# Expert 0's token list from a product of its own, and its up products in plain fp32

## The diff under test

- Routing: while the last tiles are placed, one-hot rows are made of expert 0's ranks alone (`first_hot`), and eight products with a column of token numbers (`first_val`) give expert 0's list in one column of PSUM. The first gather takes its indices from there. The full table's last products stand behind expert 0's row turns.
- Expert 0's rows, once turned, are copied to `xT_first`, and its up products are made in plain fp32 from the weights as loaded (`up_first`): eight of w1, four of w3, expert 1's row turns, four of w3. Nothing of expert 0's w1, w3 and rows is split.
- The queue stores x2 of the last two tiles and starts expert 0's w1 load ahead of the stores of the last two h2 tiles.
- ScalarE and VectorE take expert 1's first splits in another order; expert totals go to PSUM bank 6 instead of 3. The runs of `keep_busy` change: 28, 8 and 28 in the place of 28, 28, 36, 14 and 10.
- Some semaphores are merged (exponentials, angles, SSM weights), with the same order of waits; those lines are left out below.

```diff
@@ -211,6 +211,9 @@
         tabi = tabf.bitcast(I32)
         ovf = at(48840, OVF + 2, parts=1)
         rowhot = at(M0 + 4096, 2, NT, P)
+        first_hot, first_rank, first_val = at(20480, NT, P), at(R1 + 896, NT), at(R1 + 904, NT)
+        first_idx = at(R1 + 912, 1).bitcast(I32)
+        xT_first = at(8192, KC, P)
         blkval = arena[:, M0 + 8704:M0 + 9728].rearrange("p (k i v e) -> p k i v e", k=2, i=NT, v=2)
         ovval = arena[:, M0 + 9728:M0 + 10240].rearrange("p (k i v o) -> p k i v o", k=2, i=NT, v=2)
@@ -445,16 +450,22 @@
             sp.dma_start(fnorm, ffn_norm[0].partition_broadcast(P)).then_inc(fnorm_in, 16)
             sp.wait_ge(y_out_filled, NT)
             sp.dma_start(w13[0][1], w3_e[0]).then_inc(W13_IN[0][1], 16)
-            for i in range(NT):
-                if i == NT - 1:
-                    sp.wait_ge(out_filled, NT)
-                    sp.dma_start(w13[0][0], w1_e[0]).then_inc(W13_IN[0][0], 16)
-                    sp.wait_ge(x2_ready, NT)
-                    sp.dma_start(out_s[:, i, :], x2[:, i, :]).then_inc(out_stored, 16)
+            def store_h2(i):
                 sp.wait_ge(h2_ready, i + 1)
                 sp.dma_start(h2_s[:, i, :], h2[i % 2]).then_inc(H2_OUT[i % 2], 16)
-                if i < NT - 1:
-                    sp.dma_start(out_s[:, i, :], x2[:, i, :]).then_inc(out_stored, 16)
+
+            def store_x2(i):
+                sp.wait_ge(x2_ready, i + 1)
+                sp.dma_start(out_s[:, i, :], x2[:, i, :]).then_inc(out_stored, 16)
+
+            for i in range(NT - 2):
+                store_h2(i)
+                store_x2(i)
+            store_x2(NT - 2)
+            store_x2(NT - 1)
+            sp.dma_start(w13[0][0], w1_e[0]).then_inc(W13_IN[0][0], 16)
+            store_h2(NT - 2)
+            store_h2(NT - 1)
             sp.dma_start(w13[1][0], w1_e[1]).then_inc(W13_IN[1][0], 16)
 
             for b in range(2):
@@ -696,7 +707,7 @@
 
             settle()
             pool.indirect_dma_start(out=xg[0], out_offset=None, in_=h2_d,
-                                    in_offset=bass.IndirectOffsetOnAxis(ap=tabi[:, 0, 0:1], axis=0),
+                                    in_offset=bass.IndirectOffsetOnAxis(ap=first_idx, axis=0),
                                     bounds_check=T - 1, oob_is_err=False).then_inc(ROWS_IN[0], 16)
             pool.wait_ge(tab_ready, 2)
             prepare(0, 0)
@@ -1049,7 +1060,7 @@
 
                 if h == 0:
                     act.wait_ge(arrived, n)
-                    if not isinstance(e, int) or e >= 1:
+                    if not isinstance(e, int) or e >= 2:
 
                         act.wait_ge(FILLED[k], e)
                 c = slice(h * KC // 2, (h + 1) * KC // 2)
@@ -1069,18 +1080,22 @@
             act.wait_ge(out_filled, NT)
 
             act.sem_inc(y_saved_a, 1)
-            for h in range(2):
-                high_w13(0, 0, 0, h, W13_IN[0][0], 16)
             act.wait_ge(out_stored, 16 * NT)
             for h in range(2):
-                high_w13(1, 0, 0, h, W13_IN[0][1], 16)
-            high_xgT(0)
-            silu(0)
+                act.wait_ge((first_half_turned, xgT_filled)[h], 1)
+                act.activation(xT_first[:, 4 * h:4 * h + 4, :], psum[:, 3 + h, :].rearrange("p (c n) -> p c n", c=4),
+                               ACT.Copy).then_inc(first_rows_saved, 1)
+            act.wait_ge(first_rows_saved, 2)
+            act.sem_inc(xgTh_saved, 1)
+            for k in range(2):
+                act.sem_inc(W13H_READY[k], 2)
             for h in range(2):
                 high_w13(0, 1, 1, h, W13_IN[1][0], 16)
+            silu(0)
             high_w13(1, 1, 1, 0, W13_IN[1][1], 16)
             high_xgT(1)
             high_w13(1, 1, 1, 1, W13_IN[1][1], 16)
+            act.wait_ge(b_filled, 1)
             for h in range(2):
                 high_w2(0, 0, h, W2_IN[0], 16)
@@ -1617,13 +1632,21 @@
                 for i in range(i0, i1):
                     tt(prior[:, i + 1, :], prior[:, i, :], both[:, i, :], A_)
                 dve.sem_inc(picks_ready, 1)
-                dve.wait_ge(expg_done, part + 1)
+                tt(first_val[:, i0:i1], both[:, i0:i1, 0], tokf[:, i0:i1], M_)
+                dve.wait_ge(exp_done, 2 * part + 1)
                 link(dve.reduce_sum(t_, eg, AX))
-                dve.wait_ge(expe_done, part + 1)
+                dve.wait_ge(exp_done, 2 * part + 2)
                 ts(a1, dif, 1.0, None, A_)
                 tt(t_, t_, a1, M_)
                 link(dve.reciprocal(gate[:, 0, i0:i1], t_))
                 tt(gate[:, 1, i0:i1], gate[:, 0, i0:i1], dif, M_)
+
+            def make_first_hot(part):
+
+                for i in range(*ROUTE[part]):
+                    last = dve.tensor_scalar(first_hot[:, i, :], iota_j[:, :], first_rank[:, i:i + 1], None, ALU.is_equal)
+                link(last)
+                dve.sem_inc(first_hot_made, 1)
 
             def place(part):
                 i0, i1 = ROUTE[part]
@@ -1633,9 +1656,17 @@
                 order, bk, rw, f0 = (v_[:, :, i0:i1] for v_ in (order_, nth, row, first))
                 vt, vg = val[:, 0, :, i0:i1], val[:, 1, :, i0:i1]
                 dve.wait_ge(ranks_filled, part + 1)
+                link(dve.tensor_copy(first_rank[:, i0:i1],
+                                     psum[:, RANK_BANK[part], 0:n_t * NE].rearrange("p (t e) -> p t e", e=NE)[:, :, 0]))
+                if part == 1:
+                    make_first_hot(1)
                 tt(wk, pk, psum[:, RANK_BANK[part], 0:n_t * NE].rearrange("p (t e) -> p t e", e=NE).unsqueeze(1).to_broadcast(every), M_)
                 dve.sem_inc(ranks_saved, 1)
                 link(dve.reduce_sum(order, wk, AX))
+                if part == 1:
+                    dve.wait_ge(first_rows_filled, 1)
+                    ts(first_idx, psum[:, 5, 0:1], SKIP_ROW, None, A_)
+                    dve.sem_inc(tab_ready, 1)
                 ts(bk, order, 63.5, 1.0 / P, S_, M_)
                 ts(bk, bk, ROUND, None, A_)
                 ts(bk, bk, ROUND, None, S_)
@@ -1655,8 +1686,6 @@
                 v_ = psum[:, bank, 0:2 * (c1 - c0)].rearrange("p (v b) -> p v b", v=2)
                 half = P // 2
                 ts(tabi[:, c0:c1:2, 0], v_[:, 0, 0::2], SKIP_ROW, None, A_)
-                if c0 == 0:
-                    dve.sem_inc(tab_ready, 1)
                 for to, src in ((slice(0, half), slice(half, P)), (slice(half, P), slice(0, half))):
                     ts(tabi[to, c0 + 1:c1:2, 0], v_[src, 0, 1::2], SKIP_ROW, None, A_)
                     link(dve.tensor_copy(tabf[to, c0 + 1:c1:2, 1], v_[src, 1, 1::2]))
@@ -1682,6 +1711,8 @@
                                          st[:, 104 + i:105 + i], fnorm.rearrange(qc, c=KC), M_, M_).then_inc(h2_ready, 1)
 
             for i in range(NT):
+                if i == NT - 1:
+                    make_first_hot(0)
                 dve.wait_ge(out_filled, i + 1)
                 xi = x2[:, i, :].rearrange("p (a n) -> p a n", a=2)
                 if i == 0:
@@ -1699,7 +1730,7 @@
             choose(1)
             place(1)
 
-            ts(nov, psum[:, 3, 0:NE], 63.5, 1.0 / P, A_, M_)
+            ts(nov, psum[:, 6, 0:NE], 63.5, 1.0 / P, A_, M_)
             ts(nov, nov, ROUND, None, A_)
             ts(nov, nov, ROUND + 1.0, 0.0, S_, ALU.max)
             dve.wait_ge(tab_filled, 2)
@@ -1738,9 +1769,10 @@
 
             dve.sem_inc(y_saved_v, 1)
             dve.wait_ge(idxs_copied, 1)
-            rest_w13(0, 0, 0)
-            rest_xgT(0)
-            rest_w13(1, 0, 0)
+            for k in range(2):
+                dve.sem_inc(W13_SPLIT[k], 2)
+            dve.sem_inc(xgT_saved, 1)
+            rest_w13(0, 1, 1)
 
             link(dve.memset(one32, 1.0))
             link(dve.tensor_tensor_scan(novend, one32, nov, 0.0, M_, A_))
@@ -1769,13 +1801,12 @@
             dve.sem_inc(ov_slots, 1)
             dve.sem_inc(ov_table, 1)
 
-            rest_w13(0, 1, 1)
+            rest_xgT(1)
             hidden(0)
-            rest_xgT(1)
+            rest_w13(1, 1, 1)
             dve.wait_ge(ov_filled, 1)
             save_table(NE, NBLK, 7)
             dve.sem_inc(ov_tab_ready, 1)
-            rest_w13(1, 1, 1)
             rest_w2(0, 0)
             with dve.Fori(0, NS // 2 - 1) as it:
                 for b in (1, 0):
@@ -2187,18 +2218,28 @@
                 pe.wait_ge(picks_ready, 2 * part + 2)
                 last = pe.matmul(o, ones[:, :], prior[:, i0:i1].rearrange("p t e -> p (t e)"), start=False, stop=True)
                 if part == 1:
-                    last = pe.matmul(psum[:, 3, 0:NE], ones[:, :], prior[:, NT, :], start=True, stop=True)
+                    last = pe.matmul(psum[:, 6, 0:NE], ones[:, :], prior[:, NT, :], start=True, stop=True)
                 last.then_inc(ranks_filled, 1)
 
-            def table(part):
+            def first_block_rows(part):
 
                 i0, i1 = ROUTE[part]
-                for k in range(2):
```

(88 more changed lines are left out.)

## The computation

```python
def hier_moe(h, w_grp, b_grp, w_exp, b_exp, w1, w3, w2):
    grp_logits = (xf @ w_grp) + b_grp
    g_sel = jnp.argmax(grp_logits, axis=-1)
    exp_logits = ((xf @ w_exp) + b_exp).reshape(N, N_EGROUPS, EXP_PER_GROUP)
    p_in = jax.nn.softmax(exp_logits[rows, g_sel], axis=-1)
    top_p, top_i = lax.top_k(p_in, TOP_K)
    ...
    expert_id = (g_sel[:, None] * EXP_PER_GROUP + top_i)
    y = grouped_experts(xf, expert_id, gates, w1, w3, w2)

def expert_block(args):            # 128 rows of one expert; D = 1024, D_FF_E = 512
    xb, e = args
    hb = jax.nn.silu(xb @ w1[e]) * (xb @ w3[e])
    return hb @ w2[e]
```

## The kernel as it stood

| what | before |
|---|---|
| time, median of 3 runs (range) | 1178.26 us (1176.86 to 1180.11) |
| the profiled execution's own span | 1175.1 us |
| TensorE busy (PE) | 1120.2 us, 95% of the span |
| VectorE busy (DVE) | 976.7 us, 83% |
| ScalarE busy (ACT) | 704.7 us, 60% |
| GpSimd busy (POOL) | 375.2 us, 32% |
| chain that ended last | PE 81%, DVE 11%, issue 3%, ACT 2%, DMA 1% |
| DMA | 260.98 MB, mean 222 GB/s |

### One profiled run, no edit

One profiled execution on the slowest core, in us unless ns is written; L12 is line 12 of the kernel. 1 busy time (PEld: TensorE's weight loads), 2 busy tenths in 40 slices (PEclk: granted clock), 3 DMA queues, 4 the chain that ended last, 5 costly groups with the idle time before them and its releaser, 6 DMA issues.

```text
span 1175.1 us, 16105 instructions
## 1 busy us (share of the span) xinstructions
PE 1120.2 (95%) x5810; PEld 870.0 (74%) x5810; DVE 976.7 (83%) x1203; ACT 704.7 (60%) x825; POOL 375.2 (32%) x350
## 2 busy tenths in 40 slices
PE   5999999899999799998999999999999999999996
PEld 3457465766676587888888888888888888888884
DVE  5999989766657753378999999999999999999993
ACT  6521227755556541224677777777777777777772
POOL 4231012379970000113153332342332232332321
PEclk9999999999999999998999999999999999999998
DMA  8300010000005012227999999999999999999962
GB/s 294 98 1 1 1 21 10 1 1 1 2 27 226 1 37 90 108 108 263 409 370 367 375 407 378 386 406 386 396 387 385 384 373 373 392 381 369 394 233 45
DMA packets 40841, 260.98 MB, mean 222 GB/s; under 512 B 16366, under 2 KB 17114, under 8 KB 26970
## 3 DMA queue, kind: packets, MB, share of 16 engines
q1 hardware_dynamic: 30698, 243.03, 52.6%
q0 software_dynamic: 10096, 17.34, 6.0%
HBM read 252.26 MB, written 26.35 MB: 237 GB/s over the span
## 4 chain that ended last, share of the span: by engine, by line
PE 81%; DVE 11%; issue 3%; ACT 2%; DMA 1%; POOL 0%; POOLq 0%; SPq 0%; DVEq 0%; ACTq 0%
PE psum L2246 31%; PE psum L2266 15%; PE psum L1851 8%; PE psum L2151 7%; PE psum L2060 4%; PE psum L2090 3%; PE psum L1904 3%; DVE arena L1144 3%; PE psum L2236 2%; PE psum L2078 2%; PE psum L2252 1%; DVE am L1497 1%; DVE w_rest L1672 1%; PE psum L2046 1%; DMA arena<-in_x 1%
## 5 line engine op out<-in xcount | busy, mean ns | idle before, releaser
L1672 DVE TENSOR_TENSOR w_rest<-w,w_high 128x2048 fp32r<-128x2048 f32 x136 | 305.3, 2286 | 17.3 <-ACT w_high L1056 15.6
L1056 ACT ACTIVATE w_high<-w 128x2048 fp32r<-128x2048 f32 x136 | 256.4, 1915 | 44.8 <-PE psum L2246 41.4
L2246 PE MATMUL psum<-w_high,xgT_high 128*128 128x512 f32 x544 | 214.9, 395 | 1.9 <-DVE xgT_rest L1717 1.9
L2246 PE MATMUL psum<-w_rest,xgT_high 128*128 128x512 f32 x544 | 212.5, 391 | 0.0
L2246 PE MATMUL psum<-w_high,xgT_rest 128*128 128x512 f32 x544 | 212.0, 390 | 0.0
L1724 DVE TENSOR_TENSOR w_rest<-w,w_high 128x2048 fp32r<-128x2048 f32 x66 | 148.0, 2285 | 0.0
L691 POOL DMA_INDIRECT out<-arena,idx x34 | 93.6, 2752 | 92.5 <-DVE arena L1737 85.4
L1066 ACT ACTIVATE w_high<-w 128x2048 fp32r<-128x2048 f32 x66 | 122.4, 1906 | 0.0
L2246 PEld LDWEIGHTS psum<-w_high,xgT_high 128*128 128x128 f32 x544 | 102.2, 188 | 22.5 <-issue 1.2
L2246 PEld LDWEIGHTS psum<-w_rest,xgT_high 128*128 128x128 f32 x544 | 102.1, 188 | 21.5
L2246 PEld LDWEIGHTS psum<-w_high,xgT_rest 128*128 128x128 f32 x544 | 102.2, 188 | 20.3
(11 more groups left out here) (303 smaller groups left out, 2049.6 us busy)
## 6 DMA issues: line engine op xcount, KB each, us to landing
w<-in_w SPq DMA_DIRECT2D x102, 2048.0 KB, 10.3
arena<-in_x SPq DMA_DIRECT2D x5, 1024.0 KB, 8.9
h_scratch<-arena SPq DMA_DIRECT2D x8, 512.0 KB, 2.6
out<-arena SPq DMA_DIRECT2D x8, 512.0 KB, 3.6
arena<-in_x SPq DMA_DIRECT2D x1, 3072.0 KB, 20.5
arena<-in_w_in SPq DMA_DIRECT2D x1, 2688.0 KB, 10.8
arena<-in_w_in SPq DMA_DIRECT2D x1, 2048.0 KB, 13.6
wout_y_raw<-in_w_out SPq DMA_DIRECT2D x1, 2048.0 KB, 7.9
```

Source lines behind the costliest of these rows:

```text
L1056: act.activation(w13h[k][:, c, :], w13[b][k][:, c, :], ACT.Copy).then_inc(W13H_READY[k], 1)
L1672: dve.tensor_tensor(w13l[b][k][:, c, :], w13[b][k][:, c, :], w13h[k][:, c, :].bitcast(F32), S_).then_inc(W13_SPLIT[k], 1)
L2246: last = pe.matmul(psum[:, k, :], x_[:, c, :], w_[:, c, :], start=(c == 0 and n == 0), stop=(c == KC - 1 and n == 2))
```

## Expected

It took a chain through four engines, not TensorE's rate, as the bound; an earlier first gather, nearly cancelled by a 4 us wait for expert 1's gather, put the start near 574 and gave 1177.0 us, 8 times in 10 between 1171.0 and 1182.5.

## Timing with the edit

Change in run time: +0.22%.

| what | before | after |
|---|---|---|
| time, median of 15 runs each (range) | 1178.14 us (1176.26 to 1180.48) | 1180.60 us (1177.64 to 1183.52) |
| ratio, 95% interval | | 1.0022 (1.0015 to 1.003) |
| span of the profiled execution | 1175.1 us | 1177.7 us |
| DVE busy, ACT busy | 976.7, 704.7 us | 969.7, 698.3 us |

The change costs 2.6 us, 0.22%; it lies clear of no change and inside the 0.3% band.

What follows compares the result with a forecast made beforehand.

Steps and rivals of the forecast that it cites:

- the likeliest case: Whole kernel: time within 0.3% of before, chance 0.47; faster by over 0.3% had 0.33, slower 0.20.
- the lower clock after TensorE's wait: After TensorE's wait for expert 1's gather: a fall of the granted clock makes the start perhaps 1 us later.
- The list is ready sooner: Routing: expert 0's list no longer needs the table, so the first gather is issued at about 544.5, before at 549.50 us.
- Expert 0's rows land at 549.5: First gather, sharing the DMA engines with expert 1's w1 load: rows at about 549.5 instead of 553.15 us.
- Splitting expert 0 leaves the chain: Expert 0's matrices: some 9 us of VectorE's and 7 us of ScalarE's splitting leave the chain.
- Plain fp32 costs 13.9 us for 16 products instead of 10.9: Expert 0's up products on TensorE: 13.9 us for 16 in plain fp32, against 10.9 us for 48 split products.
- Expert 1's gather takes 9 to 10 us: Second gather: issued at about 556.6 instead of 554.1, lands near 566; TensorE wants it at 562, waits 4 us.
- Then 0.9 for the turns, 3.4 for four products, 3.5 for the overflow table: TensorE after expert 1's gather lands: these three times in us give a start of the unbroken expert products near 574.
- the sign of the shift: Start of the unbroken expert products: near 574 instead of 574.27 us, the gain nearly cancelled.
- The chance that the gather lands by 562: Favourable case for expert 1's gather: the unbroken products start at 568 to 569 and the kernel ends at 1172 us.
- The time moves by the shift of that start: From the start of the unbroken expert products TensorE has no gap the change touches, so kernel time follows that start.

## Review

### Why the prediction was wrong

The forecast was 1177.0 us, 1.3 us less than before, with no change beyond 0.3% as the likeliest case; measured was 1180.6 us, a ratio of 1.0022 (1.0015 to 1.003), so 2.6 us more by the ratio (2.5 by the medians). The measured time lies inside the forecast range and the change is smaller than 0.3%, but it is on the other side of the kernel before, and beyond the measurement's uncertainty. Two steps failed: the lower clock after TensorE's wait, put at "perhaps 1" us and left out of the sum, took 1.9 us; and the time did not move by the shift of the start of the unbroken products alone, which gives only 0.6 to 1.1 us of the 2.6.

**The main cause of the outcome.** The early gain is eaten up by a wait for the second gather. The first gather and the first product start earlier (4.2 and 6.2 us against the trace before, 3.6 and 5.6 against three more traces of kernels whose stage is as before), but the second gather, expert 1's, comes only 0.1 to 0.7 us sooner, since it needs the full table, which is now finished behind the first row turns. It is issued 3.4 to 4.3 us behind three 2 MB weight loads (before: within 0.7 us of all three, and ahead of the last), takes 11.6 us to land, and TensorE stands idle for 4.1 us until it has, midway through expert 0's products. After the idle time the granted clock is 0.72 over 6 us, and the turns and last four products take 1.9 us more than at full clock. So the unbroken run of expert products starts 0.6 us later than in the trace before, and 1.1 us later than in the three others. With two of those three loads started only when the gather had landed (and the third put first), and nothing else changed, the gather took 4.9 us and the kernel 1175.23 us, a ratio of 0.9969 (0.9957 to 0.9981), 6.2 us less than the change as it stands (5.4 by the medians) and 3.1 to 3.7 us less than the kernel before. That part of the cause is shown. The rest of the measured 2.6 us, some 1.5 us, is not located in this stage, and its cause stays open (last point below).

Point by point:

- *The list is ready sooner; the first gather goes out at about 544.5 instead of 549.5 us.* Right in kind, 0.8 us too far: it went out 4.2 us sooner. VectorE first finished the gates, and 1.1 us passed between the list's last addition and the gather, as much as before.
- *Expert 0's rows land at 549.5 instead of 553.15 us, though their gather meets expert 1's w1 load.* They were there 4.5 us sooner; I had said 3.65.
- *Splitting expert 0 leaves the chain.* Right: with the splits put back and the early list kept, the kernel took 1183.6 us, a ratio of 1.0039 (1.0025 to 1.0053), as the first product then waited for the table and VectorE (31.9 us from the last x2 tile) and 48 products took 13.9 instead of 11.0 us at a lower clock.
- *Plain fp32 costs 13.9 us for 16 products instead of 10.9.* Right where the clock is full: 10.5 us for twelve, so 0.88 each, against one fp32r product every 0.228 us. The Trainium skill, page "FP8 and Floating Point Precision", section "TensorE Precision Notes", counts four passes through the array for true fp32; the rows make it 3.8 times one fp32r product.
- *Expert 1's gather takes 9 to 10 us, lands near 566 us, and TensorE waits 4 us.* Mis-sized in two parts that cancelled: it went out sooner than I said (26.1 us from the last x2 tile, which is 553.5 us on the clock of the trace before; I had 556.6) and took longer (11.6 us), and the wait was 4.1 us. It was issued 3.4 us after the last of the three loads and landed 1.9 us before it (567.6 against 569.5 us). The Trainium skill, page "DMA: Bandwidth & Descriptors", section "Queues, rings and completion order", has each DMA engine take turns between the queues that have work for it, one packet at a time; that landing, ahead of a load issued earlier, agrees with it, and the 11.6 us show that taking turns still leaves a 0.5 MB gather slow beside 2 MB loads.
- *Then 0.9 for the turns, 3.4 for four products, 3.5 for the overflow table: a start near 574 us, perhaps 1 us more for the clock.* This term of the sum failed, and with it the sign of the shift. Turns 1.39 and products 4.83 us at the lower clock: 1.9 us more, which I had put at "perhaps 1" and left out of the middle of the forecast. On the clock of the trace before the start came at 574.8 us, 0.56 us later than in that trace, where I had it 0.3 us earlier; a gather that landed 0.9 us sooner than I said hid half of the miss. With 32 transposes put into the wait, turns and products took 1.09 and 3.44 us again, which agrees with the idle time as the source of the lower clock. It is one execution of each, and with the two loads held back the clock fell as well, for 24 products and 1.6 us, with no idle time before it; so what brings the lower clock is not shown.
- *The chance that the gather lands by 562.* It held about 1 us of the gain in the number I gave. It did not come about: the gather landed 37.8 us from the last x2 tile, at 565.1 us on the clock of the trace before. Where it did come about, with two loads held back, the gather landed at 558.4 and the unbroken run started at 568.9 us on that clock, as I had said for this case; the kernel took 1175.2 us and not 1172, as the first products of that run were slow by 1.6 us and the trace that I read starts the run 0.5 us later than the three others of its stage.
- *The time moves by the shift of that start.* This step failed. The start moved by 0.56 us against the trace that I read, and by 1.1 us against three other traces with the old stage (expert 1's second up product, which includes the first products' clock, by 0.4 and by 0.9 to 1.0 us: it began 53.53 us from the last x2 tile, against 53.14 and 52.5 to 52.6). From that product to the end, seven of the eight traces take 594.2 to 594.6 us, so none of the difference shows behind the stage. Some 1.5 us of the 2.6 are left, and what differs besides in the traces is time ahead of the stage: from the landing of the first input to the last x2 tile the four traces with the new stage or a variant of it took 518.8 to 519.5 us, the four with the old one 515.6 to 518.7 us, on average 2.0 us less. No instruction of TensorE there was changed, and part of it is 30 identical products that took 3.4 to 3.6 us in the four and in one of the others, and 1.9 us in the rest. The mean granted clock of an execution tells the same: 0.990 in 15 executions of the changed kernel and 0.993 in 24 of the kernel before, where an execution with 0.001 less was on average 0.7 us longer. Whether the lower clock ahead of the stage comes with the change or with the choice of the traced executions, these runs do not settle.

The merged semaphores and the new order of the stores were each put alone into the kernel before and made no measurable difference (1178.45 and 1178.47 us, both ratios 0.9999 with intervals of 0.001 to either side).

### What to carry to other kernels

Bringing a first step forward pays only if the second is brought forward as well: here the first gather came 4.2 us sooner, the next one 0.7 us, and the engine that had gained spent 4.1 us of it waiting, then 1.9 us at a lower clock. A transfer that an engine will wait for should not be issued just behind bulk loads that nobody needs yet; holding two 2 MB loads back for some 9 us cut its landing from 11.6 to 4.9 us and was worth 5.4 to 6.2 us. And a forecast of 1 or 2 us needs a term for the granted clock: one stretch of lower clock in this stage cost 1.6 to 2.9 us, more than the change moved the start.

### What the runs showed of the hardware

- The time of one unchanged kernel on one core spreads over 4 us (1176.3 to 1180.6 in 43 executions), and its mean granted clock from 0.991 to 0.995; the two go together (correlation -0.72). Thirty identical products of the attention stage took 1.9 us in three traces and 3.4 to 3.6 us in five. One trace of each kernel is therefore no measure of a difference of 2 us: the span of the trace before (1175.1 us) was that of one of its faster executions.
- A gather of 128 rows of 4 KB took 3.3 us from issue to landing at the end of another load, 4.9 us with one 2 MB load ahead of it, and 11.6 to 12.9 us with three around it.
- TensorE's granted clock stood at 0.50 of full speed for some microseconds in this stage, and not only after idle time. After 4.1 us without work the next 8 transposes and 4 plain products took 6.2 us; after 1.8 us, with 32 transposes ahead of it, 4.5 us. After 3.5 us without work 48 products took 13.9 instead of 11.0 us. But with TensorE busy for 19 us before them, 24 products took 7.2 instead of 5.6 us.
